# Merge stage: the third tile's row norm on VectorE moved ahead of the output weights' splits

**Trace summary.** The page is one execution under the profiler, slowest core; times in us unless marked ns, Lnnn a source line. Parts: engine busy times, 40 slices in busy tenths (PEclk is TensorE's granted clock), DMA queues, the critical chain, the costliest instruction groups (busy, mean ns, idle before and its releaser), DMA issues. The chain is left out here.

```text
span 2950.5 us, 50496 instructions
## 1 busy us (share of the span) xinstructions
PE 2682.6 (91%) x21040; PEld 2052.4 (70%) x21040; DVE 1593.2 (54%) x2127; ACT 898.5 (30%) x1633; POOL 235.9 (8%) x516
## 2 busy tenths in 40 slices
PE   6989999999999899789969899999999998996998
PEld 5766777767666666568757667777676666765787
DVE  5634445535376676554356344455353766665553
ACT  3122223222354444321031222232223444443211
POOL 0011111001010011000000011110100100110000
PEclk9999999999999899889979999999999999997999
DMA  4377887767412111443243778877674121114442
GB/s 154 140 283 278 306 310 270 276 220 281 159 44 62 48 44 44 147 143 128 93 153 138 285 282 309 299 280 266 221 286 153 43 64 46 46 41 147 153 140 79
DMA packets 214458, 505.85 MB, mean 171 GB/s; under 512 B 39904, under 2 KB 110688, under 8 KB 181472
## 3 DMA queue, kind: packets, MB, share of 16 engines
q1 hardware_dynamic: 177376, 234.28, 23.9%
q0 software_dynamic: 36864, 268.45, 23.9%
HBM read 427.14 MB, written 75.50 MB: 170 GB/s over the span
## 5 line engine op out<-in xcount | busy, mean ns | idle before, releaser
L552 PE MATMUL A_acc<-A_w_hi,A_ht_hi 128*128 128x512 f32 x1728 | 727.7, 421 | 47.9 <-DVE A_w_lo L913 31.3
L552 PE MATMUL A_acc<-A_w_hi,A_ht_lo 128*128 128x512 f32 x1728 | 686.8, 397 | 0.0
L552 PE MATMUL A_acc<-A_w_lo,A_ht_hi 128*128 128x512 f32 x1728 | 686.2, 397 | 0.0
L552 PEld LDWEIGHTS A_acc<-A_w_hi,A_ht_hi 128*128 128x128 f32 x1728 | 332.6, 192 | 138.9 <-DVE A_w_lo L913 35.5
L552 PEld LDWEIGHTS A_acc<-A_w_hi,A_ht_lo 128*128 128x128 f32 x1728 | 330.9, 191 | 74.9
L552 PEld LDWEIGHTS A_acc<-A_w_lo,A_ht_hi 128*128 128x128 f32 x1728 | 332.8, 193 | 56.5
L928 DVE STREAM_TRANSPOSE A_kt<-A_kt 128x2048 f32<-128x2048 f32 x128 | 293.0, 2302 | 84.0 <-DMA A_kt<-in_cache_da_k 70.7
L518 PEld LDWEIGHTS A_ov<-A_kt,A_probs 128*128 128x128 f32 x1728 | 219.5, 204 | 71.2 <-issue 53.2
L518 PE MATMUL A_ov<-A_kt,A_probs 128*128 128x64 f32 (+1 forms) x1728 | 240.0, 294 | 10.1 <-issue 5.5
L497 PE MATMUL A_csc<-A_kt 64*128 64x512 f32 (+3 forms) x768 | 215.4, 558 | 24.1 <-ACT A_v L660 24.1
L913 DVE TENSOR_TENSOR A_w_lo<-A_w_raw,A_w_hi 128x1024 fp32r<-128x1024 f32 x96 | 116.0, 1216 | 175.1 <-ACT A_w_hi L698 174.8
(11 more groups left out here) (138 smaller groups left out, 3398.0 us busy)
## 6 DMA issues: line engine op xcount, KB each, us to landing
A_kt<-in_cache_da_k POOLq DMA_DIRECT2D x64, 1024.0 KB, 11.0
A_v<-in_cache_da_v POOLq DMA_DIRECT2D x64, 1024.0 KB, 5.7
A_kt<-in_cache_sb_k POOLq DMA_DIRECT2D x64, 1024.0 KB, 11.5
A_v<-in_cache_sb_v POOLq DMA_DIRECT2D x64, 1024.0 KB, 5.5
A_w_raw<-in_w_in SPq DMA_DIRECT2D x96, 512.0 KB, 5.2
tmp_gates<-A_stage SPq DMA_DIRECT2D x72, 256.0 KB, 2.1
D_gate<-tmp_gates SPq DMA_DIRECT2D x72, 256.0 KB, 3.5
D_w_raw<-in_w_merge SPq DMA_DIRECT2D x32, 512.0 KB, 5.8
```

Source lines behind the costliest of these rows:

```text
L552: last = nc.tensor.matmul(acc[:, acc_bank(n), :], h[:, k, rows], w[:, slot, cols], start=(k == 0 and j == 0), stop=(k == KC - 1 and j == 2))
```

**Timings so far.**

- median of 3 runs: 2948.43 us (2948.24 to 2949.64)
- profiled execution: 2952.31 us, its span 2950.5 us
- PE busy: 2682.6 us, 91% of the span
- DVE busy: 1593.2 us, 54%
- ACT busy: 898.5 us, 30%
- mean granted clock of TensorE: 0.951
- merge stage of layer 0: from about 1222 to 1474 us
- merge stage of layer 1: from about 2692 us to the end

**Reference program.**

```python
y_da = (rms_norm(o_da, subln_w) * (1.0 - lam_init)).reshape(b, t, DA_WIDTH) * jax.nn.silu(gd)
y_sb = o_sb.reshape(b, t, SB_WIDTH) * jax.nn.silu(gs)
merged = jax.nn.sigmoid(ga) * (y_da @ w_proj_da) + jax.nn.sigmoid(gb) * (y_sb @ w_proj_sb)
return x + merged @ w_out, (kd, vd, ks, vs)
```

**Modification.** DVE's `sub_norm(3)` and ACT's `root(3)` are taken out of the loop and put ahead of the splits of rows 8 to 15. The rest of what was the loop's first pass (tile 3's y, tile 2's merge, tile 1's x, tile 2's m, in layer 1 tile 1's final norm) is written out behind the splits, and the loops on ACT and DVE begin with 3. SP loads the branches of tile 3 behind weight row 11 instead of behind row 15. PE's order is not changed.

```diff
@@ SP
-                load_branches(3)
+                    if r == 2 * NC + RAW - 1:
+                        load_branches(3)
                 load_gates(2)
@@ ACT
                 root(2)
                 y_part(2)
                 m_part(1)
+                root(3)
                 for r in range(2 * NC, NW):
                     split_hi(r)
...
+                y_part(3)
+                m_part(2)
+                if final:
+                    final_square(1)
...
-                each(act, 2, NT, rows_body)
+                each(act, 3, NT, rows_body)
@@ DVE
                 y_part(2)
                 merge(1)
                 m_part(1)
+                sub_norm(3)
                 for r in range(2 * NC, NW):
                     split_lo(r)
...
+                y_part(3)
+                merge(2)
+                add_x(1)
+                m_part(2)
+                if final:
+                    final_norm(1)
...
-                each(dve, 2, NT, rows_body)
+                each(dve, 3, NT, rows_body)
```

More of the change, by code:

```diff
@@ L1212, in m_part, with final_square @@
                     take_hi(i, m_hi, "m_tr", "m_hi", "out_done")
+                def final_square(i):
+                    act.wait_ge(S["x_ready"], i)
+                    done(act, "final_stored", i * 16 - 16)
+                    nc.scalar.activation(y_out[:, :], x_out[:, :], ACT.Square, accum_out=fst[:, 0:1]).then_inc(S["fsq_done"], 1)
+                    act.wait_ge(S["fvar_ready"], i)
+                    nc.scalar.activation(fst[:, 2:3], fst[:, 1:2], ACT.Sqrt).then_inc(S["fsd_ready"], 1)
                 root(1)
@@ L1298, in m_part, with final_norm @@
                     take_lo(i, m_hi, m_lo, "m_hi", "m_lo")
+                def final_norm(i):
+                    dve.wait_ge(S["fsq_done"], i)
+                    nc.vector.tensor_scalar(fst[:, 1:2], fst[:, 0:1], 1.0 / D, EPS, ALU.mult, ALU.add).then_inc(S["fvar_ready"], 1)
+                    dve.wait_ge(S["fsd_ready"], i)
+                    nc.vector.reciprocal(fst[:, 3:4], fst[:, 2:3]).then_inc(S["frec_ready"], 1)
+                    dve.wait_ge(S["frec_ready"], i)
+                    if i == 1:
+                        dve.wait_ge(S["fw_in"], 16)
+                    nc.vector.scalar_tensor_tensor(out=y_out[:, :], in0=x_out[:, :], scalar=fst[:, 3:4], in1=fw[:, :],
+                                                   op0=ALU.mult, op1=ALU.mult).then_inc(S["final_ready"], 1)
+                    dve.wait_ge(S["final_ready"], i)
                 dve.wait_ge(S["sub_in"], 16)
```

**Effect.** Run time went down by 0.64%.

The changed kernel takes 2929.61 us (median of 12 runs, 2920.84 to 2936.93) against 2948.34 us before (12 runs beside them): ratio 0.9936, 95% interval 0.9925 to 0.9947, so 18.7 us or 0.64% less. Forecast were 2930.0 us, 18.4 less. In a second set on another occasion it took 2929.49 us, ratio 0.9931 (0.9915 to 0.9947). The profiled execution's span is 2931.0 us, before 2950.5.

What follows compares the result with a forecast made beforehand. TensorE was taken as the bound, with a hole in each layer's merge stage. Gains of 9.38 (layer 1) and 9.05 us (layer 0), 18.4 together, took the median from 2948.43 to 2930.0 us, range 2927.5 to 2936.5.

Steps and rivals of the forecast that it cites:

- The hole: TensorE's wait for the third tile's norm, ahead of that tile's y transposes: 6.92 and 7.03 us by layer would go.
- The clock behind the hole: Third tile's transposes and first output product would run at full clock, saving 2.35 us in layer 1.
- The shift of DVE and of the loads: Splits of rows 8 to 15 and loads of rows 12 to 15 come 4.3 us later, costed at nothing.
- The branches: Third tile's branch loads, issued behind weight row 11, would land by 2732.1, before DVE's norm wants them at 2732.26.
- The second m: Second tile's merge in layer 1: DVE has m at 2755.1, TensorE wants it at 2755.44; wait taken as zero.
- (d): Second tile's merge on DVE: slack 0.35 and 0.57 us; with the slowest weight-row landing TensorE waits 1.5 and 1.3 us.
- rival 1: DVE's merge becomes the bound, TensorE waits ahead of m's transposes: 2932 to 2938 us, chance 0.18.
- Step (e): TensorE's short waits ahead of transposes: up to 2.66 us they would not lower the clock, costed at zero.
- Rival 2: One layer's gain is lost, for instance in the stage following layer 0: 2939.0 to 2942 us, chance 0.04.
- Rivals 3 and 4: Late branch loads make it slower, 2958 us if landing at 22 us; or TensorE's hole stays, 2948; chance 0.03 each.

Runs made afterwards that it cites:

- the filled hole: Kernel before, with 26 unused matmuls added on TensorE behind the second projection, where it waits for the third tile's norm: ratio to before 0.9994.
- layer 0 alone: Changed kernel with layer 1's merge put back to the old order, so the change stands in layer 0 only: ratio to before 0.9950.
- the layers alone: Two kernels, each the changed one with the other layer's merge put back to the old order: ratio to before 0.9950 (layer 0), 0.9957 (layer 1).
- the kernel with the norm behind row 11: Changed kernel with tile 3's norm between the splits of weight rows 11 and 12 instead of ahead of row 8: ratio to before 0.9920, second set 0.9930.

**Why the prediction was right.**

The forecast was 18.4 us; the runs gave 18.7 (by the interval 15.6 to 22.1), the traces 18.6. The mechanism is the forecast one; that the sum came this close is partly luck. By its steps:

- The hole. Right in place and size: 6.92 and 7.03 us were forecast to go, and no wait is left before the third transposes.
- The clock behind the hole. Forecast 2.13 and 2.35; the filled hole measured 1.90 and 2.10. The table of the changed kernel has 1.93 in both layers (from y's to m's transposes 13.75 to 11.82, 13.97 to 12.04), with a little wait for m in it. Of the surplus 0.16 us a layer is a mixture of two views: the 0.87 us of a transpose at full clock is from the chain, the 1.97 from the timeline, where the same eight at full clock take 1.03.
- The shift of DVE and of the loads, 4.3 us. From the end of m's low part to the end of the last split in layer 1: forecast 2750.05 - 2732.26 = 17.8; measured 2740.08 - 2722.93 = 17.15. Row 15 landed a little sooner after its issue, and the norm ended a little sooner. The output product found its rows split.
- The branches. The norm started without a wait, as forecast.
- The second m. Slack was forecast at 0.35 and 0.57 us. Where TensorE doesn't wait for m, y's to m's transposes take 11.78 us (layer 0 alone); the four readings of the changed kernel are 11.82, 12.04, 12.85 and 12.01, so m was late by 0.04, 0.26, 1.07 and 0.23. Zero was the right price within a few tenths in three of four; the fourth is the slow landing of row 15, which stood among the bounds of (d). The gates, for which (d) had reckoned 0.9 us to spare in layer 1, were 0.58 late in layer 0. The risk was rightly put there, and rival 1 is true in its mild form.
- Layer by layer the gains were 8.69 and 9.92 instead of 9.05 and 9.38. The holes and the clock behind them are 17.8 of the 18.6 us. The other 0.8 comes from ahead of the hole, where the change was given no gain: up to the first m's transposes the changed kernel's trace is 0.32 and 0.43 us longer, its second projection 0.16 and 1.39 shorter. In layer 1 the low clock at the second projection's start ended sooner (13.34 us to the third y's transposes, before 14.73 to the projection's end), and at the second y's transposes it came where it hadn't been before (1.97 against 1.10 us). The work and its order on TensorE are the same there in both kernels, so I take this for chance in the clock; the layers alone had 9.07 and 10.82.
- Step (e) was wrong, though the sum didn't rest on it. From one row with a wait of 2.66 us and full clock I concluded that waits up to that length cost nothing. In the changed kernel 2.19 us before the same transposes brought 1.97 us, the low clock; in the kernel with the norm behind row 11 2.57 us brought 1.97 in one layer and 1.37 in the other. The sentence of the Trainium skill that I set aside (TensorE: Matmul & The Clock Gate, "The HAM clock gate": the activity is counted in stretches that run freely, whatever the kernel does) agrees with these rows, and my choice doesn't. The trace of the kernel before also had a row that I passed over when I wrote that none showed it. In its layer 0 the same transposes, after 2.64 us, took 1.30 us, and the granted clock is 0.96 from 1252.6 to 1253.4 and 0.50 in the 0.8 us behind that:

```profile
1252.59 1.30 PE L1140 MATMUL D_tr<-ident,D_o_in 128*128 128x128 f32 x8 [2.64 <-DVE D_o_in L1261]
```

Rival 2 fell: the stage behind layer 0 gave nothing back that stands out of its own scatter. Rivals 3 and 4 have no trace in the waits.

**What to carry to other kernels.**

Where an engine works its queue in order, look at what stands between a wait and the work that is ready: here a product with its weights nearly split waited behind eight transposes, whose input stood behind the last split. Before moving work forward, shift every step behind it, the loads too, and compare the new end of that chain with the time at which the bound engine comes for it; here that gave the gain to 0.4 and 0.5 us by layer, closer in the sum by luck, and named the place where the next wait would come. When single runs scatter by more than the effect, measure a length inside the trace that holds only what was moved.

**What was not expected of the hardware.**

The price of the same short wait changes from run to run, and a shorter wait is not the safer one. Ahead of the second tile's transposes TensorE waits 1.85 to 2.75 us in the ten traces in which that norm isn't moved, 20 readings. After the six waits of up to 2.42 us the eight transposes took 1.63 to 1.97 us, the low clock for most or all of them; after the 14 from 2.57 us on they took 1.09 to 1.37 us, but for one of 1.97. Waits of 2.57 us were followed by 1.10, 1.37 and 1.97 us. Why it is so no run here shows. In the first projection, too, waits of 2.12 and 2.13 us were followed by 0.60 and 1.00 of the clock.

The second projection, the same matmuls behind the same wait, took from 13.3 to 14.7 us from m's transposes to y's where y was ready, by how long the clock stayed low at its start. A slack of half a us next to it is none to count on.
